# A layer's small attention steps get written-down places between the projection's pieces

### What does this kernel compute?

```python
h = rmsnorm(x, norm_g[l])
proj = jnp.einsum('bsd,de->bse', h, w_in[l])                  # 2048 x 5824
(a_q, a_k, a_v, a_g, b_cq, b_ckv, b_kr, b_g, c_q, c_k, c_v, c_g) = jnp.split(proj, SPLIT_OFFSETS, axis=-1)
ya = swa_attention(a_q, a_k, a_v, swa_sink[l], positions)     # 8 heads, sink in the softmax
yb = mla_attention(b_cq, b_ckv, b_kr, ...)                    # 4 heads; q and k_r are rotated (rope)
yc = diff_attention(c_q, c_k, c_v, diff_lambda[l], ...)       # 4 heads, 2 softmaxes each:
#    attn = a[:, :, 0] - lam * a[:, :, 1];  out = rmsnorm(attn @ v, subln_g) * (1 - lam_init)
y = jnp.concatenate([ya * jax.nn.silu(a_g), yb * jax.nn.silu(b_g), yc * jax.nn.silu(c_g)], axis=-1)
x = x + jnp.einsum('bse,ed->bsd', y, w_out[l])
```

### What does the change do?

The computed spread of the steps over a unit's pieces is replaced by a written list for every unit from 4 to 13. The MLA output steps move one unit ahead, into the unit of their own scores, which go to pieces 0 and 1. The differential heads, which stood in units 7 to 9 with the last three in units 8 and 9, now begin and end further apart, and the preparation and the first scores of the windowed heads move from unit 9 to unit 10. VectorE's work on a differential head is split: the difference of the two softmaxes (`diff`) becomes a task of its own, which runs ahead of `add_row` where the head's output is a unit's first task (unit 9, D2). In `mla_rope` VectorE rotates the queries ahead of its two copies.

Places before, worked out from the old weights, in units 5 to 10: unit 5 soft M0 2,5; unit 6 out M0 3,4,4,5, soft M1 6,7; unit 7 out M1 2,2,3,4, prep_d 4,5,5,6, soft D0 6,7; unit 8 out D0 2,2, soft D1 3,3, out D1 5,6, soft D2 6,7; unit 9 out D2 1,2, soft D3 2,3, out D3 4,5, prep_w 5,6,6, soft W0 7,7; unit 10 out W0 3,4,4,5, soft W1 6,7. Units 4 and 11 keep theirs.

```diff
-UNIT_TASKS = {4: [("mla_rope", 0)], 5: [("soft", "M0")], 6: [("out", "M0"), ("soft", "M1")],
-              7: [("out", "M1"), ("prep_d", 0), ("soft", "D0")], 8: [("out", "D0"), ("soft", "D1"), ("out", "D1"), ("soft", "D2")],
-              9: [("out", "D2"), ("soft", "D3"), ("out", "D3"), ("prep_w", 0), ("soft", "W0")], 10: [("out", "W0"), ("soft", "W1")],
+UNIT_TASKS = {4: [("mla_rope", 0)], 5: [("soft", "M0"), ("out", "M0")], 6: [("soft", "M1"), ("out", "M1")],
+              7: [("prep_d", 0), ("soft", "D0"), ("out", "D0")], 8: [("soft", "D1"), ("out", "D1"), ("soft", "D2")],
+              9: [("out", "D2"), ("soft", "D3"), ("out", "D3")], 10: [("prep_w", 0), ("soft", "W0"), ("out", "W0"), ("soft", "W1")],
-FIXED = {12: (0, 1, 1, 2, 2, 3, 3, 4, 5, 6, 6, 7, 7), 13: (1,)}
+FIXED = {4: (1, 2, 3, 4, 5, 6), 5: (0, 1, 4, 5, 5, 6), 6: (0, 1, 4, 5, 5, 6), 7: (0, 1, 1, 2, 3, 4, 7, 7),
+         8: (1, 2, 5, 6, 6, 7), 9: (2, 3, 3, 4, 7, 7), 10: (0, 1, 1, 2, 3, 5, 6, 6, 7, 7, 7),
+         11: (2, 2, 3, 3, 4, 4, 5, 5, 6, 6, 7, 7), 12: (0, 1, 1, 2, 2, 3, 3, 4, 5, 6, 6, 7, 7), 13: (1,)}
...
             if kind == "mla_rope":
                 dve.wait_ge(pj_copied, 16 * l + 7)
-                copy(QK[:, 7:9, :], psTD[:, :])
-                copy(QK[:, 11:13, :], psTD[:, :])
                 xq = mlaq.rearrange("p t (h n) -> p t h n", h=4)
                 link(rotate(ropeq, xq[:, :, :, 128:160], xq[:, :, :, 160:192], 4))
+                copy(QK[:, 7:9, :], psTD[:, :])
                 x1, x2 = (PROJ[:, :, at:at + 32].unsqueeze(2).to_broadcast([P, TT, 2, 32]) for at in (KR, KR + 32))
                 rotate(kr2, x1, x2, 2).then_inc(rope_ready, 1)
+                copy(QK[:, 11:13, :], psTD[:, :])
                 copy(QK[:, 15, :], psTD[:, 0:S])
...
-            elif kind == "out" and arg[0] == "D":
-                h = int(arg[1])
+            elif kind == "diff":
                 dve.wait_ge(e_ready, e.next(2))
...
                 last.then_inc(c_ready, 1)
+            elif kind == "out" and arg[0] == "D":
+                h = int(arg[1])
                 dve.wait_ge(sq_ready, q_.next())
...
             for p, u in enumerate(ORDER):
+                tasks = [x for kind, arg in UNIT_TASKS.get(p + 1, ())
+                         for x in ([("diff", arg)] if kind == "out" and arg[0] == "D" else []) + [(kind, arg)]]
+                if tasks and tasks[0][0] == "diff":
+                    task(l, p + 1, *tasks.pop(0))
                 add_row(l, p)
...
-                for kind, arg in UNIT_TASKS.get(p + 1, ()):
+                for kind, arg in tasks:
                     task(l, p + 1, kind, arg)
```

### Where does the old version spend its time?

How to read it: one execution, slowest core, us unless ns; L and a number is a source line. 1 busy time by engine, 2 the same in 40 slices (tenths; PEclk the granted TensorE clock), 3 DMA queues, 4 the chain that set the end, 5 groups by cost and what they waited for, 6 DMA issues and landing times.

```text
span 2673.7 us, 29788 instructions
## 1 busy us (share of the span) xinstructions
PE 2438.7 (91%) x12149; PEld 1578.2 (59%) x12149; DVE 884.1 (33%) x1393; ACT 720.5 (27%) x1143; POOL 914.4 (34%) x408
## 2 busy tenths in 40 slices
PE   7999889998997998997989698799999999999997
PEld 5666567875665676776877576544444444444443
DVE  4122444111234346388453643212111111111113
ACT  4333344443343443433222343101100000110000
POOL 5455454864553559774434246000000000000000
PEclk9999999999998999998999789799999999999999
DMA  8666546576663654342222228399999999999994
GB/s 326 244 252 252 221 189 252 205 302 235 248 241 152 248 236 148 126 157 93 72 91 95 95 88 328 137 393 427 428 429 429 428 428 429 428 429 428 429 428 199
DMA packets 63227, 719.59 MB, mean 269 GB/s; under 512 B 14848, under 2 KB 15232, under 8 KB 19104
## 3 DMA queue, kind: packets, MB, share of 16 engines
q1 hardware_dynamic: 56512, 713.94, 65.6%
q10 hardware_dynamic: 6032, 2.87, 0.4%
q0 software_dynamic: 592, 1.49, 0.2%
HBM read 714.03 MB, written 4.24 MB: 269 GB/s over the span
## 4 chain that ended last, share of the span: by engine, by line
PE 44%; issue 37%; DVE 11%; ACT 3%; DMA 2%; POOL 2%; ACTq 0%; DVEq 0%; POOLq 0%; SPq 0%
PE bank L1794 15%; PE bank L1805 7%; PE bank L335 6%; PE bank L1843 3%; PE bank L345 3%; PE bank L1762 2%; DVE qk_t L840 2%; DMA weight_ring<-in_w_in_dram 2%; ACT w_hi_parts L2020 1%; POOL weight_ring_parts L1719 1%; PE bank L1878 1%; PE bank L1895 1%; DVE qk_t L838 1%; DMA weight_ring<-in_w_out_dram 1%; PE bank L425 1%
## 5 line engine op out<-in xcount | busy, mean ns | idle before, releaser
L1719 POOL TENSOR_TENSOR weight_ring_parts<-weight_ring,w_hi_parts 128x1024 fp32r<-128x1024 f32 (+2 forms) x368 | 872.3, 2386 | 705.2 <-ACT w_hi_parts L2020 704.7
L2020 ACT ACTIVATE w_hi_parts<-weight_ring 128x1024 fp32r<-128x1024 f32 (+2 forms) x368 | 379.1, 1042 | 693.0 <-PE bank L1805 305.1
L1114 POOL TENSOR_TENSOR rms_out<-rms_in,minus_half 128x2 f32<-128x2 f32 x2 | 3.4, 1682 | 984.0 <-DVE rms_in L1439 971.3
L1794 PE MATMUL bank<-w_hi_parts,h_t_parts 128*128 128x512 f32 (+1 forms) x768 | 221.0, 413 | 6.3 <-ACT w_hi_parts L2020 6.3
L1219 PE MATMUL bank<-weight_ring,qk_t 128*64 128x512 f32 x1024 | 224.1, 592 | 0.0
L1794 PE MATMUL bank<-w_hi_parts,x_res_parts 128*128 128x512 f32 (+1 forms) x768 | 204.4, 391 | 0.0
L1805 PE MATMUL bank<-weight_ring_parts,h_t_parts 128*128 128x512 f32 (+1 forms) x768 | 196.5, 385 | 0.0
L1794 PEld LDWEIGHTS bank<-w_hi_parts,h_t_parts 128*128 128x128 f32 x768 | 139.5, 198 | 55.2 <-issue 21.7
L1794 PEld LDWEIGHTS bank<-w_hi_parts,x_res_parts 128*128 128x128 f32 x768 | 145.7, 196 | 31.2
L1219 PEld LDWEIGHTS bank<-weight_ring,qk_t 128*64 128x64 f32 x1024 | 77.7, 137 | 142.7 <-issue 142.7
L1805 PEld LDWEIGHTS bank<-weight_ring_parts,h_t_parts 128*128 128x128 f32 x768 | 142.8, 192 | 29.6
(11 more groups left out here) (424 smaller groups left out, 3426.8 us busy)
## 6 DMA issues: line engine op xcount, KB each, us to landing
weight_ring<-in_w_in_dram SPq DMA_DIRECT2D x64, 2048.0 KB, 7.7
weight_ring<-in_ada_w_dram SPq DMA_DIRECT2D x48, 2048.0 KB, 11.6
weight_ring<-in_expert_w_gate_dram SPq DMA_DIRECT2D x32, 2048.0 KB, 26.3
weight_ring<-in_expert_w_up_dram SPq DMA_DIRECT2D x32, 2048.0 KB, 15.4
weight_ring<-in_expert_w_down_dram SPq DMA_DIRECT2D x32, 2048.0 KB, 21.0
weight_ring<-in_w_out_dram SPq DMA_DIRECT2D x24, 2048.0 KB, 7.7
proj<-in_expert_w_gate_dram SPq DMA_DIRECT2D x16, 2048.0 KB, 24.1
proj<-in_expert_w_down_dram SPq DMA_DIRECT2D x16, 2048.0 KB, 18.7
```

The source lines that it names most:

```text
L1719: nc.gpsimd.tensor_tensor(weights(split, True), weights(split, False), rounded(split).bitcast(f32), ALU.subtract)\
L1794: nc.tensor.matmul(bank[2 * (v % 2) + t][:, 0:width], part(k, t), w[:, n, :], start=first and part is hi and n == 0, stop=False)
L2020: A_(rounded(split), weights(split, False), ACT.Copy).then_inc(w_hi_ready, 1)
```

### How long did it take before?

| what | value |
|---|---|
| time, median of 3 | 2673.03 us (2672.11 to 2675.17) |
| profiled execution | 2675.53 us, its span 2673.7 us |
| TensorE busy | 2438.7 us (91%) |
| first layer, unit 3 (112.5 to 138.1 us) | 25.60 us, busy 25.60, granted clock 1.00 |
| unit 4 (138.1 to 174.7) | 36.60 us, busy 30.25, clock 0.91 |
| unit 8 (274.1 to 316.1) | 42.00 us, busy 35.33, clock 0.96 |
| unit 9 (316.1 to 367.75) | 51.65 us, busy 40.15, clock 0.87 |
| unit 10 (367.75 to 397.9) | 30.15 us, busy 30.15, clock 1.00 |

### Faster or slower?

Slower: a run takes 0.58% more time than it did.

The change makes the kernel slower: 2686.15 us (median of 12, 2680.19 to 2696.78) against 2671.78 (median of 12); the ratio is 1.0058, 95% interval 1.0046 to 1.0071. The profiled execution of the changed kernel, 2696.78 us, is the slowest of its twelve, so its span is 21.3 us over that of before where the medians differ by 14.4.

The account below looks back on a forecast made before the run. TensorE was taken to bound both layers, multiplying or waiting for VectorE in units 4 to 9. Gains of 12.7 + 22 + 12, about 47 us, less about 20 us of new waits gave 27 us: 2646 us, range 2631 to 2660.

Parts of the forecast that it names:

- The waits that were to go: TensorE's waits for rotated queries (12.7 us) and differential heads' differences (25.0 us): the first should go, 3 us of the latter stay.
- The six steps that were forecast to come some 1 us early: Steps at piece 1: D1's scores and the second transposes of prep_d and prep_w, some 1 us early, six times.
- half of 12.7 and 3 of clock: Rotated queries: 12.7 us of waits gone, plus 3 us of low clock, at 1.5 us for each long wait.
- The wait for the row: Scores of M0 and M1, ahead of piece 0, wait for the modulation's row: about 3 us in each of four places.
- some 1.5 us of low clock behind it: Slow first matmuls after each of the four row waits: some 1.5 us each, 18 us with the waits.
- small waits of about 1 us: Early steps at piece 1 and W1's scores standing together; 10 us less about 8 us of vanishing small waits.
- The way that the forecast named for a slower end: VectorE, slowed by GpSimd, keeps flips waiting; only the rope wait goes, new waits of about 20 us win: about 2678 us.

### Why was the prediction wrong?

The forecast was 2646 us, 27 faster; it came out 14.4 slower. The main causes are two waits that the new places made: the MLA scores' wait for the modulation's row (with the scores freed from it the changed kernel took 2663.57 us instead of 2686.15) and steps of the attention heads at the end of a unit that stood, on ScalarE and in one unit on GpSimd too, behind the work on the next unit's weights (with these steps put first it took 2649.08). With both taken away it took 2620.50, which is 52 us faster than the 2672.48 of the kernel before in the same runs.

- **The waits that were to go went: right.** The differential heads' flips were forecast to wait 3 us instead of 25.0, and wait 3.2; the rotated queries' 12.7 us fell to 2.2. The six steps that were forecast to come some 1 us early waited 5.1 us in all. Unit 4 got 7.0 us shorter in the first layer, against the 7.9 that the forecast gave each layer (half of 12.7 and 3 of clock).
- **The wait for the row: seen, but mis-sized.** The forecast named the four waits and gave each about 3 us, which is what they took (3.15). The term that failed is "some 1.5 us of low clock behind it": in the profiled execution it was 4.3 to 4.6 us per place (unit 5 of the first layer busy 38.05 us with the wait, 33.47 without). The 1.5 came from the wait of the rotation, behind which two groups of matmuls lost that together (2.05 and 1.72 us against 1.17 and 1.07). There the clock had fallen within the wait of 6.35 us (it reads 0.77 over the wait) and was full again about 4 us after it. Behind the row's wait of 3.15 us it reads 0.98 in the wait and 0.50 only after it, so that nearly all of 10 us at the low clock fell on work. By the profiled units the four waits with the low clock behind them cost some 30 us instead of 18; by the medians 23 to 29. What sets the length of the low stretch stays open: behind the same wait two places of another run lost only 1.5 and 3.0 us. The MLA places alone, put into the kernel before, made it 26.4 us slower.
- **The steps at pieces 6 and 7: missed altogether.** The forecast set out from TensorE either multiplying or standing at a step of VectorE. That nearly held before (2.1 us of the waits in units 4 to 9 of the first layer were for ScalarE's copies); after the change 10.9 us in units 7 to 10 were. The sum took the new places of the differential and windowed heads as a matter of VectorE's chain and of steps standing together, with small waits of about 1 us. It left out that ScalarE works through one list, in which a step comes after the rounding of the piece two ahead. From piece 6 on that piece belongs to the next unit, and its half of the weights landed late in the unit (at 276.6 us in a unit that began at 250.67). ScalarE waited for such transfers before too, 21.7 us in units 7 to 10 of the first layer against 24.0 after. But then in unit 8 TensorE stood 3.85 us at D1's flip while the half landed, D3 stood at pieces 4 and 5, where the piece two ahead is still the unit's own, and the other steps behind a transfer were not wanted yet, or cost little (1.73 us at the windowed heads' first scores in unit 9). With those waits gone and D0 and D3 at piece 7, the transfer came last: waits of 4.19, 4.91, 4.32 and 2.41 us in one layer, with low clock behind three of them. The wait of 4.91 us, at D2's second scores, came through GpSimd as well: its subtraction for the next unit's piece ran from 316.96 to 319.30 us, ahead of the inverse root that the norm of D1's output needed, and VectorE frees the score tile only behind that. Putting both engines' steps first cut units 7 to 10 from 158.8 to 136.4 us, and ScalarE no longer waited for a transfer there.
- **What the spreading brought was there, and was paid out again.** Without those late steps units 7 to 10 are 22.6 us shorter than before in the first layer and about 26 in the second; about 4 of that per layer is M1's output, which moved to unit 6 (unit 7 took 30.89 us instead of 35.20 where the MLA part alone was moved).
- **The way that the forecast named for a slower end** (2678 us) was another one: VectorE, held up by GpSimd, keeping the flips as late as before. That didn't happen; the flips waited 3.2 us in all, although VectorE still took 5.06 us for D1's difference, during which GpSimd was subtracting, against 0.88 for D3's, when it was not.

ScalarE's order is also what the Trainium skill says in "PSUM — Partial Sum Buffer", section "Engine vs sequencer instructions": the queues of ScalarE, VectorE and GpSimd are strictly first in, first out. The trace agrees: the copy that TensorE wanted at 275.05 us ran at 278.51, right behind the two roundings whose weights had landed at 276.6.

One size stays open. By the units, freeing the scores from the row saves some 30 us in the changed kernel and putting the steps first 44.5; the medians show 22.6 and 37.1 there, and 28.6 (2649.08 to 2620.50) and 43.1 (2663.57 to 2620.50) where the other edit was in as well. The profiled execution of the changed kernel is its slowest, 10.6 us over the median. That may be the reason, as the low clock behind one and the same wait varied from 1.5 to 4.6 us, but no other execution of that kernel was traced.

### What carries over to other kernels?

When a step moves to another place in a queue, go through everything that each engine does ahead of it at the new place, and not only the chain that made the step late at the old one. A helper that works ahead (here rounding two pieces on) reaches into the next stage's data near the end of a stage: let a step that others wait for go before it there. A wait that is written for a whole shared tile should count only the users whose results are read, above all where the latest user is something unrelated.

### What was not expected?

The low clock behind a wait can cost more than the wait itself: 4.6 us behind 3.15 in most of the places seen, though 1.5 and 3.0 in two others behind the same wait. The waits of 0.7 to 1.6 us that remain in units 7 to 10 once ScalarE takes its steps first have none behind them; the granted clock of those units reads 1.00. The Trainium skill, "TensorE: Matmul & The Clock Gate", section "Part 1: The HAM clock gate (the "warmup" mystery)", says that the engine's normal state is the slow one and that activity releases it. The trace agrees: the scores took 1.22 us a pair behind the row's wait, against 0.70 where that wait was taken away, and the clock rose again under work.
